# Convolution LayerNorm about a pivot, with its sums gathered while the convolution still runs

### What is the reference?

```python
def conv_module(u, state, w_in, b_in, w_dw, b_dw, ln_g, ln_b, w_out, b_out):
    a = u @ w_in + b_in
    glu = a[..., :D_MODEL] * jax.nn.sigmoid(a[..., D_MODEL:])
    xin = jnp.concatenate([state.astype(glu.dtype), glu], axis=1)
    y = lax.conv_general_dilated(xin, w_dw[:, None, :], window_strides=(1,), padding='VALID',
                                 dimension_numbers=('NWC', 'WIO', 'NWC'),
                                 feature_group_count=D_MODEL) + b_dw      # 31 taps, each channel by itself
    yf = y.astype(jnp.float32)
    mu = jnp.mean(yf, axis=-1, keepdims=True)
    var = jnp.mean(jnp.square(yf - mu), axis=-1, keepdims=True)
    yn = (yf - mu) * lax.rsqrt(var + EPS) * ln_g + ln_b
    z = jax.nn.silu(yn) @ w_out + b_out
    return z, xin[:, -(CONV_WIDTH - 1):]
```

### Which lines change?

The first chunk's mean over its 128 channels, taken while the third chunk's taps run, becomes a pivot per token. It is exact to take the LayerNorm of values less a pivot: the mean of the deviations is subtracted from them, and the variance is the mean square of the deviations less their mean squared. Chunks 3 to 7 start their taps from minus the pivot, so that deviations come out of them, while chunks 0 to 2 get one subtraction each. The deviations of chunks 0 to 6 are added up by GpSimd's transfers that add to what stands at their target (`accum_op=ALU.add`), each waiting for the one before, into a tile SDEV. ScalarE squares each chunk between its other work, and the squares of chunks 0 to 5 are added up in the same way into SSQ. What is left for the end are ones over SDEV, SSQ and three single tiles. The correction by the mean of the deviations is put between the scalings of the output stage.

```diff
@@ TensorE
             for u in range(1, NC):
+                if u == U_PIVOT:
+                    pe.wait_ge(S["ld_const"], 16)
+                    pe.wait_ge(S["conv_done"], 1)
+                    pe.wait_ge(S["tap_used"], 2)
+                    pe.wait_ge(blk_free, B_CONV + 2 * u)
+                    ones(2, F[:, 0, :], True, True).then_inc(S["ln_sums"], 1)
                 for mb in range(2):
+                    if u == U_PIVOT and mb == 1:
+                        pe.wait_ge(S["ln_act"], 1)
                     glu_block(u, mb)
                 taps_pe(pe, u - 1)
             taps_pe(pe, NC - 1)
...
-            means(0, NC - 1)
-            pe.wait_ge(S["conv_done"], NC)
-            pe.wait_ge(S["tap_used"], NC + 1)
-            means(NC - 1, NC).then_inc(S["stat_ready"], 1)
-            states_out(0)
-            for c in range(NC):
-                pe.wait_ge(S["dev_ready"], c + 1)
-                pe_ones(pe, TMP[c % 2], c == 0, c == NC - 1).then_inc(S["dev_used"], 1)
+            pe.wait_ge(S["dev_sq"], NC - 1)
+            ones(4, DSQ[0], True, False)
+            pe.wait_ge(S["sq_added"], SQ_ADDED)
+            ones(4, SSQ, False, False)
+            states_out(0)
+            pe.wait_ge(S["ln_dve"], NC)
+            pe.wait_ge(S["dev_added"], 16 * (NC - 1))
+            ones(0, SDEV, True, False)
+            pe.wait_ge(S["tap_used"], NC + 1)
+            ones(0, F[:, NC - 1, :], False, True).then_inc(S["ln_sums"], 1)
+            pe.wait_ge(S["ln_act"], 2)
+            ones(4, TMP[0], False, True).then_inc(S["ln_sums"], NC - 2)
@@ ScalarE
+            def squared(*chunks):
+                for c in chunks:
+                    i = SQ_ORDER.index(c)
+                    if c < U_PIVOT:
+                        act.wait_ge(S["ln_dve"], c + 1)
+                    else:
+                        act.wait_ge(S["conv_done"], c + 1)
+                        act.wait_ge(S["tap_used"], c + 2)
+                    if i >= 2:
+                        act.wait_ge(S["sq_added"], 16 * (i - 1))
+                    act.activation(DSQ[i % 2], F[:, c, :], ACT.Square).then_inc(S["dev_sq"], 1)
+
             for u in range(1, NC):
                 diags_act(act, u - 1, 0, N_DG)
+                if u == U_PIVOT:
+                    act.wait_ge(S["ln_sums"], 1)
+                    act.activation(two(NPIV[:, :]), PS[:, 2:4, 0:HT], ACT.Copy, scale=-1.0 / P).then_inc(S["ln_act"], 1)
                 glu(u)
                 diags_act(act, u - 1, N_DG, TAPS[u - 1])
-            diags_act(act, NC - 1, 0, TAPS[NC - 1])
+                squared(*{5: (0,), 6: (1, 3), 7: (2, 4)}.get(u, ()))
+            diags_act(act, NC - 1, 0, N_DG)
+            squared(5)
+            diags_act(act, NC - 1, N_DG, TAPS[NC - 1])
...
-            for c in range(NC):
-                act.wait_ge(S["mean_ready"], 1 + c)
-                if c >= 2:
-                    act.wait_ge(S["dev_used"], c - 1)
-                L(act.activation(TMP[c % 2][:, :], F[:, c, :], ACT.Square), S["dev_ready"], wait=False)
+            squared(6)
             state_rows(0)
-            act.wait_ge(S["dev_used"], NC)
-            rstd_act(act, L, 2)
+            act.wait_ge(S["tap_used"], NC + 1)
+            act.activation(TMP[0][:, :], F[:, NC - 1, :], ACT.Square).then_inc(S["ln_act"], 1)
+            act.wait_ge(S["ln_sums"], 2)
+            act.activation(two(QV[:, :]), PS[:, 0:2, 0:HT], ACT.Square, scale=1.0 / D).then_inc(S["ln_act"], 1)
+            act.activation(two(TMP[3][:, :]), PS[:, 0:2, 0:HT], ACT.Copy, scale=1.0 / D).then_inc(S["ln_act"], NC - 3)
+            act.wait_ge(S["stat_used"], 2)
+            L(act.activation(TMP[2][:, :], TMP[2][:, :], ACT.Ln, bias=EPS_COL))
+            L(act.activation(RS[:, :], TMP[2][:, :], ACT.Exp, scale=-0.5), S["std_ready"], wait=False)
@@ VectorE
-                if j == TAPS[c]:
+                if j == TAPS[c] and c >= U_PIVOT:
+                    if c == U_PIVOT:
+                        dve.wait_ge(S["ln_act"], 1)
+                    ins = dve.scalar_tensor_tensor(out, x, w, NPIV[:, 0:SEQ], ALU.mult, ALU.add)
+                elif j == TAPS[c]:
                     ins = dve.tensor_scalar(out, x, w, VEC[:, c + V_BDW:c + V_BDW + 1], ALU.mult, ALU.add)
...
+            def early_deviation(c):
+                dve.wait_ge(S["conv_done"], c + 1)
+                dve.wait_ge(S["tap_used"], c + 2)
+                dve.tensor_tensor(F[:, c, :], F[:, c, :], NPIV[:, :], ALU.add).then_inc(S["ln_dve"], 1)
...
                 products_bias(c)
+                if c > U_PIVOT and c - U_PIVOT - 1 < U_PIVOT:
+                    early_deviation(c - U_PIVOT - 1)
...
-            dve.wait_ge(S["stat_ready"], 1)
-            L(dve.tensor_scalar(two(TMP[3][:, :]), STAT, 1.0 / D, None, ALU.mult), S["stat_used"])
-            for c in range(NC):
-                L(dve.tensor_tensor(F[:, c, :], F[:, c, :], TMP[3][:, :], ALU.subtract), S["mean_ready"], wait=False)
+            dve.wait_ge(S["ln_sums"], NC)
+            dve.wait_ge(S["ln_act"], 3)
+            dve.scalar_tensor_tensor(two(TMP[2][:, :]), STAT, 1.0 / D, two(QV[:, :]), ALU.mult, ALU.subtract).then_inc(S["stat_used"], 2)
+            dve.wait_ge(S["ln_act"], NC)
+            centre(0)
+            centre(1)
             rstd_dve(dve, 1)
             for c in range(NC + 1):
...
+                if c == 1:
+                    for d in (2, 3, 4):
+                        centre(d)
...
+                if 2 <= c < 5:
+                    centre(c + 3)
@@ GpSimd
+            def add_up(dst, src, s):
+                n = n_added[s]
+                if n:
+                    pool.wait_ge(S[s], 16 * n)
+                    pool.dma_start(dst, src, accum_op=ALU.add).then_inc(S[s], 16)
+                else:
+                    pool.dma_start(dst, src).then_inc(S[s], 16)
+                n_added[s] = n + 1
...
+            add_dev(0)
+            add_sq(0)
+            add_dev(3)
+            add_dev(1)
+            add_sq(1)
+            add_sq(3)
+            add_dev(4)
+            add_dev(2)
+            add_sq(2)
+            add_sq(4)
+            add_dev(5)
+            add_sq(5)
+            add_dev(6)
             pool.wait_ge(S["tap_full"], NC)
             conv_states(pool)
```

More of the change, by code:

```diff
@@ L267, in trunk @@
         assert e <= p_at + 8704
+        (NPIV, SDEV), e = over(z_at, ("neg_pivot", [P, T], F32), ("dev_sum", [P, T], F32))
+        assert e <= top[0], (e, top[0])
+        (SQ1,), e = over(g_at + 5120 + 2 * D * 4, ("dev_sq1", [P, T], F32))
+        assert e <= end_at, (e, end_at)
+        SSQ, DSQ = CST[:, C_COS:C_COS + T], (CST[:, C_SIN:C_SIN + T], SQ1[:, :])
         QA, QB = [None] * 3, [None] * 3
@@ L329, in trunk @@
         ld_stg = [sem(f"ld_pairs{b}") for b in range(DB)]
-        S["dev_used"], S["dev_ready"], S["mean_ready"], S["silu_ready"] = S["g_full"], S["g_hi"], S["g_lo"], S["g_dve"]
+        S["ln_sums"], S["ln_act"], S["ln_dve"], S["silu_ready"] = S["g_full"], S["g_hi"], S["g_lo"], S["g_dve"]
+        S["dev_added"] = S["stat_ready"]
+        S["sq_added"], SQ_ADDED = S["q_turned0"], 16 * (NC - 2)
+        S["dev_sq"], DEV_SQ = S["var_ready"], NC - 1
         S["st_full"] = S["g_s1"]
@@ L526, in trunk @@
         FIRST = [sum(TAPS[:c]) for c in range(NC)]
+        U_PIVOT = 3
+        SQ_ORDER = (0, 1, 3, 2, 4, 5, 6)
         assert all(t % TURNS == 0 for t in TAPS)
@@ L1240, in ffn_act @@
             ple(0)
-            act.wait_ge(S["var_ready"], l + 1)
+            act.wait_ge(S["var_ready"], DEV_SQ + l + 1)
             L(act.activation(TMP[3][:, :], TMP[2][:, :], ACT.Ln))
@@ L1544, in rope_q @@
             def rope_q(c):
-                dve.wait_ge(S[f"q_turned{c // 4}"], 64)
+                dve.wait_ge(S[f"q_turned{c // 4}"], 64 + (0 if c // 4 else SQ_ADDED))
                 L(dve.tensor_tensor(RS[:, :], QC[:, c, :], CST[:, C_COS:C_COS + T], ALU.mult), wait=False)
@@ L2699, in _, with ones @@
             states()
+            def ones(banks, src, first, last):
+                for h, cc in enumerate(HALVES):
+                    m = pe.matmul(PS[:, banks + h, 0:HT], ONE, src[:, cc], start=first, stop=last)
+                return m
             for u in range(1, NC):
+                if u == U_PIVOT:
[4 more added lines that the diff above has]
+                    ones(2, F[:, 0, :], True, True).then_inc(S["ln_sums"], 1)
                 for mb in range(2):
+                    if u == U_PIVOT and mb == 1:
+                        pe.wait_ge(S["ln_act"], 1)
                     glu_block(u, mb)
@@ L2711, in states_out @@
                     m.then_inc(S["bank_full"], 1)
[L2713 to L2720, removed]
-            pe.wait_ge(S["tap_used"], NC)
-            means(0, NC - 1)
-            pe.wait_ge(S["conv_done"], NC)
-            pe.wait_ge(S["tap_used"], NC + 1)
-            means(NC - 1, NC).then_inc(S["stat_ready"], 1)
-            states_out(0)
-            for c in range(NC):
-                pe.wait_ge(S["dev_ready"], c + 1)
```

(76 more changed lines are left out.)

### What does the profiler show before the change?

The page is one execution under the profiler, slowest core; times in us unless marked ns, Lnnn a source line. Parts: engine busy times, 40 slices in busy tenths (PEclk is TensorE's granted clock), DMA queues, the critical chain, the costliest instruction groups (busy, mean ns, idle before and its releaser), DMA issues.

```text
span 1616.5 us, 31344 instructions
## 1 busy us (share of the span) xinstructions
PE 1555.7 (96%) x13432; PEld 1431.3 (89%) x13432; DVE 951.8 (59%) x1230; ACT 739.6 (46%) x1289; POOL 191.3 (12%) x202
## 2 busy tenths in 40 slices
PE   7999899999999999999989779999999999999998
PEld 7788598999999999999979555566999999999998
DVE  6998547667383746734442465663476755647472
ACT  5434555436162544522332357664444442626352
POOL 1000000002020110010340352210000110202000
PEclk9999999999999999999999889999999999999999
DMA  7543143222223152332247200002223242323321
GB/s 203 146 120 96 43 161 108 96 80 95 84 92 118 52 166 77 105 113 82 79 144 221 86 1 1 1 1 79 79 73 99 65 131 79 105 66 98 113 79 56
DMA packets 140153, 149.21 MB, mean 92 GB/s; under 512 B 6706, under 2 KB 131458, under 8 KB 139423
## 3 DMA queue, kind: packets, MB, share of 16 engines
q1 hardware_dynamic: 138351, 138.23, 27.3%
q0 software_dynamic: 1664, 8.98, 1.9%
HBM read 132.08 MB, written 10.87 MB: 88 GB/s over the span
## 4 chain that ended last, share of the span: by engine, by line
PE 85%; DVE 6%; ACT 4%; issue 2%; SPq 2%; DMA 1%; ACTq 0%; DVEq 0%
PE ps L414 47%; PE ps L807 5%; PE ps L806 5%; PE ps L805 5%; PE ps L547 2%; PE ps L1637 2%; PE ps L2163 2%; PE ps L2141 2%; PE ps L1476 1%; PE ps L1477 1%; PE ps L1478 1%; PE ps L2084 1%; PE ps L2142 1%; DVE w_lo L399 1%; PE ps L600 1%
## 5 line engine op out<-in xcount | busy, mean ns | idle before, releaser
L414 PE MATMUL ps<-hid_hi,w_hi 128*128 128x272 f32 x1280 | 268.9, 289 | 2.2 <-DVE hid_lo L2464 1.5
L414 PE MATMUL ps<-hid_hi,w_lo 128*128 128x272 f32 x1280 | 267.2, 288 | 0.0
L414 PE MATMUL ps<-hid_lo,w_hi 128*128 128x272 f32 x1280 | 266.7, 288 | 0.0
L399 DVE TENSOR_TENSOR w_lo<-w_raw,w_hi 128x2048 fp32r<-128x2048 f32 x71 | 165.3, 2328 | 159.9 <-ACT w_hi L394 159.4
L394 ACT ACTIVATE w_hi<-w_raw 128x2048 fp32r<-128x2048 f32 x71 | 135.4, 1907 | 174.8 <-PE ps L414 171.7
L414 PE MATMUL ps<-x_hi,w_hi 128*128 128x272 f32 x896 | 202.6, 293 | 11.0 <-DVE x_lo L3012 4.3
L414 PEld LDWEIGHTS ps<-hid_hi,w_hi 128*128 128x128 f32 x1280 | 201.9, 188 | 3.9 <-issue 2.3
L414 PEld LDWEIGHTS ps<-hid_lo,w_hi 128*128 128x128 f32 x1280 | 202.1, 188 | 0.0
L414 PEld LDWEIGHTS ps<-hid_hi,w_lo 128*128 128x128 f32 x1280 | 201.1, 189 | 0.0
L414 PE MATMUL ps<-x_hi,w_lo 128*128 128x272 f32 x896 | 199.2, 289 | 0.0
L414 PE MATMUL ps<-x_lo,w_hi 128*128 128x272 f32 x896 | 199.0, 289 | 0.0
(11 more groups left out here) (445 smaller groups left out, 3215.2 us busy)
## 6 DMA issues: line engine op xcount, KB each, us to landing
w_raw<-in_ffn_w_out SPq DMA_DIRECT2D x64, 512.0 KB, 4.5
w_raw<-in_ffn_w_in SPq DMA_DIRECT2D x58, 512.0 KB, 4.2
w_raw<-in_nsa_w_in SPq DMA_DIRECT2D x20, 512.0 KB, 4.6
w_raw<-in_ple_w_gate SPq DMA_DIRECT2D x16, 512.0 KB, 4.3
w_raw<-in_conv_w_in SPq DMA_DIRECT2D x15, 512.0 KB, 5.3
w_raw<-in_conv_w_out SPq DMA_DIRECT2D x8, 512.0 KB, 4.1
w_raw<-in_nsa_w_o SPq DMA_DIRECT2D x8, 512.0 KB, 4.6
conv_in_turned<-conv_in SPq DMA_DIRECT2D x16, 203.2 KB, 2.6
```

What stands on the lines that cost most here:

```text
L399: dve.tensor_tensor(WL[par][:, :], RAW[par][:, :], WH[par][:, :].bitcast(F32), ALU.subtract)\
L414: m = pe.matmul(o_, w[par][:, wcols:wcols + P], x[:, k, c_], start=f, stop=l)
```

### What were the times without the change?

| what | value |
|---|---|
| time of the kernel before, median of 3 | 1614.73 us (1611.67 to 1616.5) |
| the profiled execution's own time, its span | 1618.36 us, 1616.5 us |
| TensorE, VectorE, ScalarE, GpSimd busy in the span | 96%, 59%, 46%, 12% |
| chain that ended last, by engine | PE 85%, DVE 6%, ACT 4% |
| VectorE busy from 140 to 160 us, ScalarE in the same stretch | 15.10 us, 8.19 us |
| TensorE busy from 194.5 to 200 us, granted clock | 1.34 us, 0.69 |
| granted clock from 200 to 210 us, from 210 to 220 us | 0.83, 1.00 |

### Faster or slower?

Change in run time: -0.3%.

| | before | after |
|---|---|---|
| median of 19 runs each | 1614.89 us | 1610.62 us (1607.33 to 1614.38) |
| ratio to before | | 0.997, 95% interval 0.9962 to 0.9978 |
| span of the profiled execution | 1616.5 us | 1612.5 us |

A forecast was written before the change was run, and what follows sets the result against it. TensorE was taken to pace the convolution (19.74 of 20 us busy), with LayerNorm a chain behind the last tap. About 11 us saved less 4 given back made nearly 7, so 1608 us, range 1603 to 1615.

The forecast's parts named there:

- By that alone the root would stand at about 183 to 184, 11 us earlier: LayerNorm behind the last tap (about 175.3 us): only last-chunk adds, ones, mean steps, Ln and Exp remain, root 11 us earlier.
- The chain of adding transfers level with the taps: GpSimd's queue, from about 164 us: 4.5 us per transfer, last landing at 178 to 179, later if adding costs more.
- The pivot's ones, 1 us, and the room on VectorE for the early subtractions: During the convolution: ones cost TensorE 1 us; subtractions of 0.7 us each fit VectorE's idle tenth.
- I take 1 us: Before the last chunk's taps: adding transfers beside those turning that chunk, where TensorE already waits 2.00 us, cost 1 us.
- Subtractions of the mean between the splits that feed the projection, up to 1 or 2 us: Before the output projection: three centring subtractions fall between the splits and give back up to 1 or 2 us.

### Why was the prediction right, and where one of its terms was off?

**The time, right.** Forecast were 1608 us in a range of 1603 to 1615 and most likely a gain; measured were 1610.62 against 1614.89 us, ratio 0.997 (0.9962 to 0.9978), a gain of 4.3 us where nearly 7 had been summed. The forecast gave 0.58 to a gain of over 0.3% and 0.3 to a change within 0.3%; what came lies on the border of the two. The main cause of the gain: the two passes of ones over eight chunks, and the subtraction and squares between them, no longer stand behind the last tap. That stretch, up to the output projection, fell from 23.35 to 12.47 us, by 10.9 us. Nearly half of it is the sums of the deviations by transfers: with these put back on TensorE at the end, ones took 5.4 us more and the kernel 1615.66 us, ratio 0.9997 (0.9985 to 1.001), so that the gain was gone.

**"By that alone the root would stand at about 183 to 184, 11 us earlier": right in its length, in part by luck.** This is 7.7 to 8.7 us behind the last tap; measured were 188.81 - 180.41 = 8.4 us. But one piece was another. The sum had the mean's copy and square one behind the other, about 1.4 us, and one group of ones, 1.0 us. Measured, the copy and square ran on ScalarE (185.49 to 186.63 us) while TensorE took ones over the last chunk's squares (185.32 to 186.5), a piece that the sum left out, and three groups of ones took 2.90 us. And the last tap was not where the sum had put it.

**The chain of adding transfers level with the taps: right that they do not bind.** The last of the squares was forecast to land at 178 to 179 us and landed at 178.2; the last of all, that of the seventh chunk's deviations, landed at 179.6, ahead of the last tap (180.41), and TensorE never waited for a sum. Where the taps ended 2.7 us sooner, at 177.70, by a filling of TensorE's idle time, the stretch behind them stayed at 12.5 us, but there the last transfer landed only 0.4 us before its sum was used. By the medians of their kinds the transfers took 3.5 to 4.5 us, as the attention layer's copies in the kernel before (4.5). Beside the turning of the last chunk, though, two adding ones took 4.9 and 5.2 us, and two plain copies in their place 3.6 and 4.5.

**The pivot's ones, 1 us, and the room on VectorE for the early subtractions: right.** The ones took 1.16 us. From 120 to 140 us VectorE went from 18.00 to 18.96 us busy, and TensorE's 19.74 stayed.

**"I take 1 us" for the transfers beside the turning of the last chunk: mis-sized, 4.1 us.** This is the term that failed. Two things were left out. First, the delay is larger: TensorE's wait for the turned rows went from 2.00 to 3.46 us, as the last turning transfer took 4.75 instead of 3.69 us and SyncE issued it later. Second, the sum had no term for the clock: in the longer idle time the granted clock fell from 1.00 to 0.50, and the taps took 10.27 instead of 7.63 us. From ScalarE's last gate (its sigmoid for the last chunk, behind which that chunk's rows are turned) to the last tap it was 20.2 us instead of 16.1. With the two transfers beside the turning cut to one partition the stretch was 15.8 us, the clock stayed at 1.00, and the kernel took 1607.4 us, ratio 0.9948 (0.9933 to 0.9964). With them in full, but TensorE kept busy by matmuls without use, the clock also stayed at 1.00 and the stretch was 17.65 us: so of the 4.1 us the clock is 2.6 and the delay 1.5. The delay is in part that of adding: with plain copies of the same bytes TensorE waited 2.51 us instead of 3.46.

The Trainium skill, "TensorE: Matmul & The Clock Gate", "Part 1: The HAM clock gate", says that the throttled 1.2 GHz is the default and that activity of the array releases 2.4 GHz; the two levels and the slow stretch behind idle time are what the rows here show (clock 0.50, taps 10.27 us). The Trainium skill, "DMA: Bandwidth & Descriptors", "Issuing engines are not separate DMA queues", says that transfers of the scalar, sync and gpsimd queues run on the same 16 engines and interleave. This trace agrees: GpSimd's transfers delayed SyncE's, at a DMA share of 0.91 and 0.99.

**Subtractions of the mean between the splits that feed the projection, up to 1 or 2 us: right, at the lower end.** From the root to the projection it is 4.07 us (192.88 - 188.81) where 3.75 had stood (198.66 - 194.91). The second block of the projection starts 5.0 us earlier, at 208.14 instead of 213.14, though the first started 5.8 us earlier: ScalarE waits four times for VectorE, 1.6 us in all, so the last chunk's split (204.63 instead of 209.2 us) moves less than the projection, and the split of the next weights behind it ends at 208.0 us, when TensorE is already done (206.8). Both together are 1.1 us.

The sum by the two profiled executions: 10.9 less 5.1 (1.0 at the last gate, the pivot's, and 4.1 behind it) less 0.8 is 5.0 us, which still stands at 253.90 against 258.88 us; the spans differ by 4.0, the medians by 4.3. The last 1 us lies within what executions of one kernel differ by (1607.33 to 1614.38).

What stays open: the two profiled executions took 1618.36 and 1614.30 us, each about 3.5 us over its kernel's median, and the changed kernel's had a mean granted clock of 0.985 over its span, where its 19 executions have 0.988 on average. The stretch at the lower clock can be shorter: in three other kernels whose clock fell in the same place, the taps took 8.90, 9.13 and 9.24 us, 1.3 to 1.6 more than at full clock, against 2.6 here. The fall is hardly a matter of one trace, though. The mean granted clock of the span, recorded for every execution, averages 0.9880 over the changed kernel's 19, 0.9901 over 12 with TensorE's idle time filled, and 0.9895 over 46 of the kernel before, not all on one chip. It does not show every fall: ten executions with plain copies, whose one trace has a shorter fall, also average 0.9901.

Two plain copies put beside the turning in the kernel before lengthened the stretch from the gate to the last tap in its trace (18.0 instead of 16.1 us), but no loss could be measured (1616.61 us, ratio 1.0002, 0.9992 to 1.0012). The second of them came after the last turning transfer had been issued, so this run is no clean measure of copying against adding. In which executions the clock falls after an idle time of 2.3 us is not shown, as only one of each kernel has a trace.

### What carries over to other kernels?

Work that is moved off the critical path onto transfers still meets whatever transfers lie on the path: look up which of them the busiest engine waits for, and keep bulk traffic out of that window; here two adding transfers of 272 KB cost 4.1 of the 10.9 us won. Price a delay of TensorE by the rows at both clock levels, since a wait that grows from 2.0 to 3.5 us can cost more by the slow matmuls behind it (2.6 us in this trace) than by its own length (1.5 us). And sums over chunks can leave the end of a normalisation by way of a pivot and adding transfers, if the last transfer lands before the ones over its sum begin; here it did by 0.4 us once the taps ended early.

### What was not expected of the hardware?

- Ahead of the last chunk's taps the granted clock fell to 0.50 with idle times of TensorE of 3.46, 3.3, 2.51 and 2.3 us, and stayed at 1.00 with 2.00, 1.7 and 0.23 us, in one execution each. With 2.51 us the wait itself passed at 1.00, and the fall came about 0.9 us into the taps (at 170.4 us).
- By the medians, adding and copying transfers of 272 KB landed in about the same time (3.5 to 4.5 us). Beside the turning of the last chunk they did not: adding ones took 4.9 and 5.2 us, copies in their place 3.6 and 4.5. The last turning transfer took 4.75 us beside adding ones, 4.21 beside copies and 3.40 beside transfers of one partition.
- SyncE's second issue of the turning took 0.94 us beside an adding transfer (1.03 and 0.88 in the two kernels with filling), and 0.60 us beside a copy or a transfer of one partition.
- A float32 matmul call of 272 columns is two matmuls in the trace: 12 calls took 5.76 us, 24 of them.
